# GpSimd takes two multiplications out of VectorE's decoding of the best expert pairs

## The chip, the cores and the metric

The kernel is one program on one core of a Trainium2 chip. The time is the device time of one execution in microseconds (us), taken as the median of several runs. The core has five engines with a queue of instructions each, which meet only through semaphores: TensorE (PE in the profile, its weight loads PEld), VectorE (DVE), ScalarE (ACT), GpSimd (POOL) and SyncE (SP, which only starts transfers here).

## What is computed

The kernel is one layer of a hybrid encoder (a state-space branch and a windowed attention branch, merged, then a mixture of 16384 very small experts) over 1152 tokens of width 1024. The change lies in the choice of the experts. For each token and each of 8 heads, two halves of a query are scored against 128 keys each, the best 16 of each half are kept, and the best 16 of the sums of their pairs are the experts:

```python
q = (tb @ wq).astype(jnp.float32).reshape(PEER_BLOCK, PEER_HEADS, 2, D_HALF)
s = jnp.einsum("thid,hikd->thik", q, keys)
sv, si = lax.top_k(s, PEER_TOPK)
comb = sv[:, :, 0, :, None] + sv[:, :, 1, None, :]
comb_idx = si[:, :, 0, :, None] * N_KEYS + si[:, :, 1, None, :]
...
fv, fi = lax.top_k(comb, PEER_TOPK)
eidx = jnp.take_along_axis(comb_idx, fi, axis=-1)
w = jax.nn.softmax(fv, axis=-1)
```

The kernel must turn each place `fi` of a best pair back into the two key numbers `si` that made it. It has no gather for that on VectorE, so it compares, multiplies and sums.

## The kernel before, in words

The program is a row of phases, each in a function of its own with its own tiles and semaphores. A phase begins with a barrier of all engines (`begin`, L119 to L122) and so does the clearing of its semaphores at its end (L97 to L100). Nothing of a later phase starts before the slowest engine of the one before has finished.

The phase in question is `phase_picks` (L1539 to L1814). It handles 9 tiles of 128 tokens (NT = 9), 8 heads (PH = 8) and two halves of a head (HALVES = 2), so 16 periods. In a period TensorE multiplies the tokens by one block of the query weights (`queries`, L1612), turns 8 blocks of 128 experts each (`turn_experts`, L1624, a second job that lays the expert rows out for a later phase, with a load by SP at L1594 and a store by ScalarE at L1687 for each of 128 blocks), and halfway through it multiplies the queries of the period before by the keys (`scores`, L1633). ScalarE rounds the query weights (L1670), copies queries (L1675, L1676), expert rows (L1684) and scores (L1692) out of PSUM. GpSimd has nothing to do in this phase.

VectorE goes through `head` (L1773) once for each head i, in program order:

1. `best_sums(i - 1)`, L1742: the 50 candidate sums of the head before, and their best 16 (`top16`, L1515).
2. `rest_of_weights(i + 1, 0)`, L1731: the low part of the next head's query weights for half 0, for which TensorE waits.
3. `best_of_half(i, 0)`, L1733: it waits for ScalarE's copy of the scores (L1692), then the best 16 of 128 scores.
4. `keys_of_best(i - 1)`, L1754: the decoding, below.
5. `rest_of_weights(i + 1, 1)`, L1731, the same for half 1; then `best_of_half(i, 1)`.

After the eighth head come `best_sums` and `keys_of_best` once more (L1802, L1803), so there are eight decodings, and then the softmax of the best sums (L1805 to L1814), after which the phase ends.

The decoding works on `hot`, a tile of 128 partitions by 9 x 16 x 16 = 2304 numbers, which lies in the tile `pk_area` (so the profile calls it). Twice in each decoding VectorE makes a comparison into `hot` (L1760, L1769), multiplies it in place by a small tile that is spread over it (L1761 by `delta`, L1770 by the key numbers `idx_f`) and sums it over its last axis (L1762, L1771). `pk_area` also holds the replaced scores and the candidate sums of the steps around, so there is one `hot` only. Each of these steps waits for the one before by a semaphore: `ch.link` (L84) issues an instruction and then waits for it, `ch.step` issues it alone.

Of the kernel before, what the change touches and what calls it, by code (L numbers as in the profile page):

```python
# [11 lines left out]
P = 128  # L12
# [5 lines left out]
NT = T // P  # L18
# [26 lines left out]
PH, TOPK = 8, 16  # L45
# [10 lines left out]
ALU = mybir.AluOpType  # L56
# [3 lines left out]
START = 1  # L60
# [1478 lines left out]
def phase_picks(nc, io, per, scr, hd, hg, picks, at, share):  # L1539
# [9 lines left out]
    with ExitStack() as ctx:  # L1549
# [16 lines left out]
        ps, pst = pb("pk_ps", [P, HALVES, 3, 512]), pb("pk_pst", [P, 2, 512])  # L1566
        k_in, w_hi, w_lo, mm, q_r, sc_mm, sc_r, done = (sem("pk_" + n, HALVES) for n in ("kin", "whi", "wlo", "mm", "qr", "scmm", "scr", "done"))
        chain, e_in, e_out, out_r, w_in = (sem("pk_" + n) for n in ("chain", "ein", "eout", "outr", "win"))
        tr, copied, ru_out = sem("pk_tr", 2), sem("pk_copied", 2), sem("pk_ruout", 2)
        ru_in, ru_turned, ru_st = (sem("pk_" + n, RING) for n in ("ruin", "ruturned", "rust"))  # L1570
        block = begin(nc, ctx)
# [7 lines left out]
        @block.sync  # L1579
        def _(sp):  # L1580
            def load_weights(n, s, first=False):
                if not first:
                    sp.wait_ge(w_lo[1 - s], (n if s == 0 else n + 1) + START)
                sp.dma_start(w[:], io["w_query"][ds(n * 2 + s, 1)].rearrange("m p k c -> p (m k) c")).then_inc(w_in, 16)

            def load_keys(n, s):
                sp.wait_ge(sc_mm[s], n + START)
                sp.dma_start(keys[:, s], io["keys"][ds(n * 2 + s, 1)].rearrange("m d k -> d (m k)")).then_inc(k_in[s], 16)

            def load_experts(n, s, first, end):  # L1590
                for k in range(first, end):
                    j, e, m = tile_of(n, s, k)
                    sp.wait_ge(ru_turned[e], m * 2 + START)
                    sp.dma_start(raw_u[:, e], io["expert_u"][ds(j, 1)].rearrange("e p k c -> p (e k) c")).then_inc(ru_in[e], 16)  # L1594

            def period(n, s, more):
                load_experts(n, s, 0, RING)
                if more:
                    load_weights(n + s, 1 - s)
                load_keys(n, s)  # L1600
                load_experts(n, s, RING, TURNS)

            load_weights(0, 0, True)
            with sp.Fori(0, PH - 1) as n:
                for s in range(HALVES):
                    period(n, s, True)
            period(PH - 1, 0, True)
            period(PH - 1, 1, False)
# [57 lines left out]
        def _(act):  # L1666
# [53 lines left out]
            for e in range(RING):  # L1720
                act.wait_ge(ru_st[e], N_KEYS // RING * 16 + START)

        @block.vector
        def _(dve):
            v = nc.vector
            wide = lambda x: x.to_broadcast([P, NT, TOPK, TOPK])
            all_tiles = lambda x: x.unsqueeze(1).to_broadcast([P, NT, TOPK])

            def rest_of_weights(n, s):
                dve.wait_ge(w_hi[s], n + 1 + START)  # L1730
                v.tensor_tensor(w2[1][:, s], w[:], w2[0][:, s].bitcast(F32), ALU.subtract).then_inc(w_lo[s], 1)  # L1731

            def best_of_half(ch, i, s):  # L1733
                dve.wait_ge(sc_r[s], i + 1 + START)
                ch.link(v.memset(area[:, 0, 0:1], NEG))
                top16(v, ch, val[:, s], idx[:, s], spare, score[:, s], range(NT))

            def keep_keys(i, s):
                v.tensor_copy(idx_f[:, s], idx[:, s]).then_inc(done[s], 1)
                dve.wait_ge(done[s], i + 1 + START)  # L1740

            def best_sums(ch, i):  # L1742
                a = 0
                while a < TOPK:
                    rows = WIDTHS.count(WIDTHS[a])
                    w_ = WIDTHS[a]
                    cells = comb[:, :, FIRST[a]:FIRST[a] + rows * w_].rearrange("p t (a b) -> p t a b", b=w_)
                    ch.step(v.tensor_tensor(cells, val[:, 0, :, a:a + rows].unsqueeze(3).to_broadcast([P, NT, rows, w_]),
                                            val[:, 1, :, 0:w_].unsqueeze(2).to_broadcast([P, NT, rows, w_]), ALU.add))
                    a += rows  # L1750
                ch.wait()
                top16(v, ch, best, best_at, spare[:, :, 0:CAND], comb, range(NT))

            def keys_of_best(ch, i):  # L1754
                kept = lambda n: out[:, n, :, ds(i, 1)].rearrange("p t h k -> p t (h k)")
                ch.step(v.tensor_copy(kept(2), best[:]))
                ch.step(v.tensor_copy(row_at[:], best_at[:]))
                ch.link(v.scalar_tensor_tensor(out=steps[:, :, 1:], in0=all_tiles(starts[:]), scalar=float(N_KEYS), in1=idx_f[:, 0], op0=ALU.mult, op1=ALU.add))
                ch.step(v.tensor_tensor(delta[:], steps[:, :, 1:], steps[:, :, 0:TOPK], ALU.subtract))
                ch.link(v.tensor_tensor(hot, wide(row_at[:].unsqueeze(3)), wide(starts[:].unsqueeze(1).unsqueeze(1)), ALU.is_ge))  # L1760
                ch.link(v.tensor_tensor(hot, hot, wide(delta[:].unsqueeze(2)), ALU.mult))  # L1761
                ch.link(v.tensor_reduce(code[:], hot, AX.X, ALU.add))  # L1762
                ch.link(v.tensor_copy(code_u[:], code[:]))
                ch.step(v.tensor_scalar(place_u[:, 0], code_u[:], N_KEYS - 1, None, ALU.bitwise_and))
                ch.link(v.tensor_scalar(place_u[:, 1], code_u[:], 7, None, ALU.logical_shift_right))
                ch.step(v.tensor_copy(kept(0), place_u[:, 0]))
                ch.link(v.tensor_copy(place[:], place_u[:, 1]))
                ch.link(v.tensor_tensor(place[:], row_at[:], place[:], ALU.subtract))
                ch.link(v.tensor_tensor(hot, wide(place[:].unsqueeze(3)), wide(iota.unsqueeze(1).unsqueeze(1)), ALU.is_equal))  # L1769
                ch.link(v.tensor_tensor(hot, hot, wide(idx_f[:, 1].unsqueeze(2)), ALU.mult))  # L1770
                ch.link(v.tensor_reduce(kept(1), hot, AX.X, ALU.add))  # L1771

            def head(i, before, more):  # L1773

                ch = Steps(dve, chain)
                if before is not None:
                    best_sums(ch, before)
                if more:
                    rest_of_weights(i + 1, 0)
                best_of_half(ch, i, 0)  # L1780
                if before is not None:
                    keys_of_best(ch, before)
                keep_keys(i, 0)
                if more:
                    rest_of_weights(i + 1, 1)
                best_of_half(ch, i, 1)
                keep_keys(i, 1)
                ch.link(v.memset(area[:, 0, 0:1], NEG))
                dve.sem_clear(chain)
                dve.sem_inc(chain, START)  # L1790

            for a in range(TOPK):
                v.memset(starts[:, a:a + 1], float(FIRST[a]))
            v.memset(steps[:, :, 0:1], 0.0)
            for s in range(HALVES):
                rest_of_weights(0, s)
            head(0, None, True)
            with dve.Fori(1, PH - 1) as i:
                head(i, i - 1, True)
            head(PH - 1, PH - 2, False)  # L1800
            ch = Steps(dve, chain)
            best_sums(ch, PH - 1)  # L1802
            keys_of_best(ch, PH - 1)  # L1803
            sums = out[:, 2].rearrange("p t h k -> p (t h) k")
            ch.link(v.tensor_copy(den[:], sums[:, :, 0:1].rearrange("p m k -> p (m k)")))  # L1805
            v.tensor_tensor(sums, sums, den[:].unsqueeze(2).to_broadcast([P, NT * PH, TOPK]), ALU.subtract).then_inc(e_in, 1)
            dve.wait_ge(e_out, 1 + START)
            ch.link(v.tensor_reduce(den[:], sums, AX.X, ALU.add))
            ch.link(v.reciprocal(den[:], den[:]))
            v.tensor_tensor(sums, sums, den[:].unsqueeze(2).to_broadcast([P, NT * PH, TOPK]), ALU.mult).then_inc(out_r, 1)  # L1810
            gathered = lambda n: out[:, n, DT:NT].rearrange("p t h k -> p (t h k)")
            v.scalar_tensor_tensor(out=at[:].rearrange("p t j -> p (t j)"), in0=gathered(1), scalar=float(N_KEYS), in1=gathered(0), op0=ALU.mult, op1=ALU.add)
            dve.wait_ge(out_r, 1 + START)
            v.tensor_copy(share[:].rearrange("p t j -> p (t j)"), gathered(2))  # L1814
# [651 lines left out]
```

## Time and profile before

| what | value |
|---|---|
| median of 3 runs | 5301.94 us (5300.33 to 5302.54) |
| the profiled execution, its own time | 5307.53 us |
| its span, first to last instruction | 5305.7 us |
| mean granted clock of TensorE | 0.93 |
| busy over the span: PE, DVE, ACT, POOL | 87%, 68%, 34%, 29% |
| `phase_picks` in the trace | about 2521 to 3010 us |

The profile is one execution. It lies 5.6 us (0.1%) above the median of the runs, and 1.8 us of it lie outside the span. A busy share is a mean over all phases, which have different limits; the phase of the change has to be read by itself. In the rows, an engine's name with a q behind it is its queue: register work, waits and starts of transfers, which do not count as busy. A bracket at the end of a row of a timeline says how long the engine was idle ahead of it, and for whom.

### The profile page before, as it was taken

The numbers are of one execution on the slowest core, as the hardware profiler recorded it, in microseconds if no ns is written. First come the engines' busy times: TensorE is split into PE (matmuls) and PEld (weight loads), VectorE is DVE, ScalarE is ACT, GpSimd is POOL, SyncE is SP. The second block draws the span as 40 slices with busy tenths as digits, with TensorE's granted clock in tenths as the row PEclk, the third lists the DMA queues.
The fourth block names the chain that finished last, engine by engine and source line by source line (L and its number), as shares of the span: only waits on it lengthen the run. The fifth ranks groups of instructions, "written<-read, shape, count | busy, mean of one in ns | idle before, by whom it ended". The sixth has DMA issues, their size and how long they took to land. (4 is left out here: it accounts for less than half of the span.)

```text
span 5305.7 us, 83850 instructions
## 1 busy us (share of the span) xinstructions
PE 4605.5 (87%) x28787; PEld 4251.3 (80%) x28787; DVE 3586.0 (68%) x6877; ACT 1782.4 (34%) x3697; POOL 1526.5 (29%) x1356
## 2 busy tenths in 40 slices
PE   5999999788887969874888376999999999999995
PEld 3999999677775649873887366999999999999994
DVE  3011555454554641234599997999999999999997
ACT  3111333323232641111444394333333333333332
POOL 0000000111110000000000002777777777777773
PEclk8999999888887889997999798999999999999997
DMA  3332222222222232342999157999999999999995
GB/s 134 126 135 84 83 89 89 113 105 104 105 105 73 53 114 92 134 150 83 357 351 334 68 197 248 358 366 364 368 361 362 371 362 362 367 363 365 369 361 197
DMA packets 349645, 1170.31 MB, mean 221 GB/s; under 512 B 40000, under 2 KB 91328, under 8 KB 342080
## 3 DMA queue, kind: packets, MB, share of 16 engines
q0 software_dynamic: 147456, 536.94, 27.2%
q1 hardware_dynamic: 159328, 483.07, 25.6%
q10 hardware_dynamic: 42720, 148.52, 7.3%
q8 instruction: 76, 1.25, 0.1%
q14 instruction: 65, 0.53, 0.0%
HBM read 971.20 MB, written 197.46 MB: 220 GB/s over the span
## 5 line engine op out<-in xcount | busy, mean ns | idle before, releaser
L2027 POOL DMA_INDIRECT ex_vr<-in_expert_v,ex_at x512 | 655.2, 1280 | 229.8 <-issue 152.8
L2025 POOL DMA_INDIRECT ex_ur<-scr_u_rows,ex_at x512 | 594.2, 1161 | 312.0 <-DVE ex_ur L2202 131.5
L2210 DVE SCALAR_TENSOR_TENSOR ex_acc_rows<-ex_vr,ex_wt,ex_acc_rows 128x1024 f32<-128x1024 f32 x512 | 649.5, 1278 | 42.7 <-ACT ex_wt L2130 21.1
L2202 DVE SCALAR_TENSOR_TENSOR ex_ur<-ex_ur,h_rows 128x1024 f32<-128x1024 f32 x512 | 619.5, 1219 | 16.2 <-DMA ex_ur<-scr_u_rows,ex_at 15.8
L2019 POOL COPY ex_at<-picked_at 128x4 uint32 x128 | 71.1, 555 | 1633.4 <-POOLq L121 1633.0
L897 POOL TENSOR_TENSOR sd_cts<-sd_cT,sd_ea 128x512 f32<-128x512 f32 x72 | 92.3, 1282 | 1524.0 <-ACT sd_ea L855 1524.0
L2037 PE MATMUL ex_ps<-hd_hi,ex_u_hi 128*128 128x320 f32 x2048 | 471.0, 311 | 30.4 <-DVE ex_u_lo L2176 27.6
L2037 PE MATMUL ex_ps<-hd_lo,ex_u_hi 128*128 128x320 f32 x2048 | 467.9, 310 | 0.0
L2037 PE MATMUL ex_ps<-hd_hi,ex_u_lo 128*128 128x320 f32 x2048 | 467.9, 310 | 0.0
L2128 ACT ACTIVATE ex_gel<-ex_dot 128x1 f32<-128x1 f32 x512 | 103.9, 203 | 998.9 <-DVE ex_ur L2202 862.5
L447 DVE TENSOR_TENSOR pr_w_lo<-pr_w,pr_w_hi 128x1024 fp32r<-128x1024 f32 x58 | 71.1, 1225 | 508.6 <-ACT pr_w_hi L443 508.6
L2057 PE MATMUL ex_pv<-ex_g_hi,ex_v_hi 128*128 128x320 f32 x1024 | 328.1, 320 | 52.0 <-DVE ex_acc L2196 27.7
L2037 PEld LDWEIGHTS ex_ps<-hd_hi,ex_u_hi 128*128 128x128 f32 x2048 | 343.2, 189 | 37.2 <-DVE ex_u_lo L2176 27.8
L2037 PEld LDWEIGHTS ex_ps<-hd_lo,ex_u_hi 128*128 128x128 f32 x2048 | 344.1, 189 | 0.0
L2037 PEld LDWEIGHTS ex_ps<-hd_hi,ex_u_lo 128*128 128x128 f32 x2048 | 343.6, 188 | 0.0
L311 PE MATMUL pr_ps<-h_hi,pr_w_hi 128*128 128x384 f32 x1392 | 318.6, 336 | 0.9 <-DVE pr_vd L518 0.9
L2057 PE MATMUL ex_pv<-ex_g_hi,ex_v_lo 128*128 128x320 f32 x1024 | 317.1, 310 | 0.0
L2057 PE MATMUL ex_pv<-ex_g_lo,ex_v_hi 128*128 128x320 f32 x1024 | 317.1, 310 | 0.0
L311 PE MATMUL pr_ps<-h_hi,pr_w_lo 128*128 128x384 f32 x1392 | 316.4, 334 | 0.0
L311 PE MATMUL pr_ps<-h_lo,pr_w_hi 128*128 128x384 f32 x1392 | 316.3, 334 | 0.0
L2057 PEld LDWEIGHTS ex_pv<-ex_g_hi,ex_v_hi 128*128 128x128 f32 x1024 | 193.3, 189 | 78.9 <-DVE ex_acc L2196 41.9
L311 PEld LDWEIGHTS pr_ps<-h_hi,pr_w_hi 128*128 128x128 f32 x1392 | 247.6, 188 | 4.6 <-issue 4.6
(381 smaller groups left out, 11394.5 us busy)
## 6 DMA issues: line engine op xcount, KB each, us to landing
pk_raw_u<-in_expert_u SPq DMA_DIRECT2D x128, 512.0 KB
scr_u_rows<-pk_rows_u ACTq DMA_DIRECT2D x128, 512.0 KB, 6.2
ex_u<-in_expert_u SPq DMA_DIRECT2D x128, 512.0 KB
ex_v<-in_expert_v SPq DMA_DIRECT2D x128, 512.0 KB
scr_gate<-gt_stage SPq DMA_DIRECT2D x10, 4096.0 KB
ex_gate<-scr_gate SPq DMA_DIRECT2D x32, 1280.0 KB
pr_w<-in_w_main SPq DMA_DIRECT2D x58, 512.0 KB, 4.5
scr_xbc<-pr_out ACTq DMA_DIRECT2D x32, 576.0 KB
```

The source lines that it names most:

```text
L311: last = nc.tensor.matmul(ps[:, c, 0:CW], w[a][:, k], x[b][:, k, c * CW:(c + 1) * CW], start=(k == 0 and (a, b) == SPLIT[0]), stop=(k == k ...
L447: nc.vector.tensor_tensor(w2[1][:, s], w[:, s], w2[0][:, s].bitcast(F32), ALU.subtract).then_inc(w_lo[s], 1)
L897: nc.gpsimd.tensor_tensor(cts[:, q], cT[:, s, at].unsqueeze(1).to_broadcast([P, R, P]), ea[:, q], ALU.mult).then_inc(cts_r[q], 1)
L2019: nc.gpsimd.tensor_copy(at_now[:, h], at[:, :, ds(b * 2 + h, 1)].rearrange("p s j -> p (s j)")).then_inc(now_r, 1)
L2025: nc.gpsimd.indirect_dma_start(out=ur[:, s], out_offset=None, in_=scr["u_rows"], in_offset=by).then_inc(ur_in[s], 16)
L2027: nc.gpsimd.indirect_dma_start(out=vr[:, s], out_offset=None, in_=io["expert_v"].rearrange("j i d -> (j i) d"), in_offset=by).then_inc(vr_ ...
L2037: last = nc.tensor.matmul(ps[:, c, 0:HW], u2[x][:, e, k], hd[y][:, k, c * HW:(c + 1) * HW], start=(k == 0 and (x, y) == SPLIT[0]), stop=(k ...
L2057: last = nc.tensor.matmul(pv[:, 0:HW], v2[x][:, e, d * P:(d + 1) * P], g2[y][:, r, e, c * HW:(c + 1) * HW], start=(e == 0 and (x, y) == SP ...
L2128: nc.scalar.activation(gel[:, m:m + 1], dot[:, m:m + 1], ACT.Gelu_apprx_tanh).then_inc(gel_r, 1)
L2202: v.scalar_tensor_tensor(out=ur[:, s], in0=ur[:, s], scalar=1.0, in1=rows[:, s], op0=ALU.mult, op1=ALU.mult, accum_out=dot[:, m:m + 1]).th ...
L2210: v.scalar_tensor_tensor(out=acc_g[:, s], in0=vr[:, s], scalar=wt[:, m:m + 1], in1=acc_g[:, s], op0=ALU.mult, op1=ALU.add).then_inc(row_r[ ...
```

## The change

A new GpSimd program is added to the phase. In each of eight turns it waits for VectorE's first comparison and multiplies `hot` by `delta` in place, then waits for the second comparison and multiplies `hot` by the key numbers. VectorE's two multiplications are gone; ahead of each of its two sums it waits for GpSimd. Two semaphores, `hot_r` (VectorE to GpSimd) and `hot_w` (back), count the steps. The multiplied tiles, their sizes and the order of VectorE's other steps stay as they are.

```diff
+        hot_r, hot_w = sem("pk_hot"), sem("pk_hotw")
...
+        @block.gpsimd
+        def _(pool):
+            wide = lambda x: x.to_broadcast([P, NT, TOPK, TOPK])
+            with pool.Fori(0, PH) as i:
+                pool.wait_ge(hot_r, i * 2 + 1 + START)
+                nc.gpsimd.tensor_tensor(hot, hot, wide(delta[:].unsqueeze(2)), ALU.mult).then_inc(hot_w, 1)
+                pool.wait_ge(hot_r, i * 2 + 2 + START)
+                nc.gpsimd.tensor_tensor(hot, hot, wide(idx_f[:, 1].unsqueeze(2)), ALU.mult).then_inc(hot_w, 1)
...
-                ch.link(v.tensor_tensor(hot, wide(row_at[:].unsqueeze(3)), wide(starts[:].unsqueeze(1).unsqueeze(1)), ALU.is_ge))
-                ch.link(v.tensor_tensor(hot, hot, wide(delta[:].unsqueeze(2)), ALU.mult))
+                dve.wait_ge(hot_w, i * 2 + START)
+                ch.wait()
+                v.tensor_tensor(hot, wide(row_at[:].unsqueeze(3)), wide(starts[:].unsqueeze(1).unsqueeze(1)), ALU.is_ge).then_inc(hot_r, 1)
+                dve.wait_ge(hot_w, i * 2 + 1 + START)
                 ch.link(v.tensor_reduce(code[:], hot, AX.X, ALU.add))
...
-                ch.link(v.tensor_tensor(hot, wide(place[:].unsqueeze(3)), wide(iota.unsqueeze(1).unsqueeze(1)), ALU.is_equal))
-                ch.link(v.tensor_tensor(hot, hot, wide(idx_f[:, 1].unsqueeze(2)), ALU.mult))
+                v.tensor_tensor(hot, wide(place[:].unsqueeze(3)), wide(iota.unsqueeze(1).unsqueeze(1)), ALU.is_equal).then_inc(hot_r, 1)
+                dve.wait_ge(hot_w, i * 2 + 2 + START)
                 ch.link(v.tensor_reduce(kept(1), hot, AX.X, ALU.add))
```

## Rows read from the trace of the kernel before

**Rows 1.** The page, its first line.

```profile
span 5305.7 us, 83850 instructions
```

**Rows 2.** Windows: stretch, length, busy time (x instructions) of each engine, clock, DMA.

```profile
2728.00:2779.00 51.00, 43.52 (x291) 40.09 (x290) 48.93 (x235) 21.52 (x37) 0.00 (x0) 0.93 0.91 332
```

**Rows 3.** Waits between 2520 and 3012 us: total us, times, longest us.

```profile
PEld pk_pst L1662 <- DVE pk_out L1810: 66.0, 1, 66.0
...
DVE pk_area L1735 <- ACT pk_score L1692: 10.1, 3, 5.2
...
DVE pk_area L1748 <- DVEq L1789: 4.1, 8, 0.7
```

**Rows 4.** Timeline of DVE around the first decoding: start us, us, instruction.

```profile
2615.37 0.06 DVE L1735 MEMSET pk_area<- 128x1 f32 x1 [1.26 <-ACT pk_score L1692]
...
2627.58 2.55 DVE L1760 TENSOR_TENSOR pk_area<-pk_row_at,pk_starts 128x2304 f32<-128x2304 f32 x1
```

**Rows 5.** Timeline of DVE, the last of the eight decodings.

```profile
2981.27 2.55 DVE L1760 TENSOR_TENSOR pk_area<-pk_row_at,pk_starts 128x2304 f32<-128x2304 f32 x1
...
2986.45 2.55 DVE L1762 TENSOR_REDUCE pk_code<-pk_area 128x144 f32<-128x2304 f32 x1
...
2990.54 2.56 DVE L1769 TENSOR_TENSOR pk_area<-pk_place,late_const 128x2304 f32<-128x2304 f32 x1
...
2995.72 2.55 DVE L1771 TENSOR_REDUCE pk_out<-pk_area 128x144 f32<-128x2304 f32 x1
```

**Rows 6.** Line L897: ns min/median/max, first and last start us.

```profile
L897 POOL TENSOR_TENSOR sd_cts<-sd_cT,sd_ea x72: 1258/1269/1548, 954.8 to 1615.4; 128x512 f32<-128x512 f32 x72
L897 POOLq MODIFY_POOL_CONFIG  x8: 11/11/11, 954.6 to 1480.9; - x8
```

**Rows 7.** Timeline of POOL at the start of the expert phase.

```profile
3249.85 0.18 POOL L2020 COPY ex_share<-picked_share 128x4 f32 x1
3251.08 1.14 POOL L2025 DMA_INDIRECT ex_ur<-scr_u_rows,ex_at  x1 [1.06 <-issue]
```

**Rows 8.** Groups of instructions on POOL, whole span: busy us, mean ns, idle before.

```profile
L2020 POOL COPY ex_share<-picked_share 128x4 f32 x128 | 119.7, 935 | 0.0
L897 POOL TENSOR_TENSOR sd_cts<-sd_cT,sd_ea 128x512 f32<-128x512 f32 x72 | 92.3, 1282 | 1524.0 <-ACT sd_ea L855 1524.0
```

**Rows 9.** Timeline of ACT and POOL, the first two multiplications of L897.

```profile
953.80 0.60 ACT L855 ACTIVATE sd_ea<-sd_psA 128x512 f32<-128x512 f32 x1
...
954.75 1.26 POOL L897 TENSOR_TENSOR sd_cts<-sd_cT,sd_ea 128x512 f32<-128x512 f32 x1 [954.28 <-ACT sd_ea L855]
...
957.82 0.60 ACT L855 ACTIVATE sd_ea<-sd_psA 128x512 f32<-128x512 f32 x1
...
958.50 1.27 POOL L897 TENSOR_TENSOR sd_cts<-sd_cT,sd_ea 128x512 f32<-128x512 f32 x1 [2.49 <-ACT sd_ea L855]
```

**Rows 10.** Timelines of DVE and of ACT: low weights, scores copied, scores read.

```profile
2750.77 1.23 DVE L1731 TENSOR_TENSOR pk_w_lo<-pk_w,pk_w_hi 128x1024 fp32r<-128x1024 f32 x1
...
2773.84 0.06 DVE L1735 MEMSET pk_area<- 128x1 f32 x1
...
2766.77 1.12 ACT L1692 COPY pk_score<-pk_ps 128x1152 f32<-128x1152 f32 x1 [1.32 <-PE pk_ps L1638]
```

**Rows 11.** Queue work of POOL ahead of the phase: its 39 additions to semaphores.

```profile
L114 POOLq EVENT_SEMAPHORE  x39: 17/17/17, 2517.8 to 2520.7; - x39
```

**Rows 12.** Waits of POOL, whole span: total us, times, longest us.

```profile
POOL ex_vr L2027 <- issue: 152.8, 449, 3.8
```

**Rows 13.** Windows behind TensorE's wait for the low weights; columns as in rows 2.

```profile
2745.00:2752.00 7.00, 1.08 (x9) 0.80 (x7) 6.75 (x6) 2.25 (x4) 0.00 (x0) 0.92 0.97 362
2752.00:2755.00 3.00, 2.95 (x9) 2.65 (x10) 2.92 (x18) 0.00 (x0) 0.00 (x0) 0.50 0.62 195
2755.00:2758.00 3.00, 3.00 (x14) 2.82 (x13) 3.00 (x25) 1.17 (x2) 0.00 (x0) 0.55 0.08 25
...
2768.00:2774.00 6.00, 6.00 (x45) 5.55 (x44) 5.76 (x49) 2.41 (x5) 0.00 (x0) 1.00 0.94 335
```

## The prediction

> **What bounds the kernel now.** The span is 5305.7 us and the execution 5307.53 us [rows 1]; the sum below is made against that execution and then put on the median of the runs, 5301.94 us, which lies 5.6 us lower. I read the windows of the phase first, then its waits, then VectorE's timeline. The window shows one turn of `head` in the middle of the phase: VectorE is busy 48.93 of 51 us, TensorE 43.52, ScalarE 21.52, GpSimd not at all, and the DMA engines have a share of 0.91 [rows 2]. Two resources are nearly full, so the waits must decide. TensorE waits 66.0 us in one piece for VectorE's last product, near the phase's end: whatever TensorE and the transfers do, they are long done when VectorE ends [rows 3]. VectorE's own waits, seen from the other side, are small: for ScalarE's scores 10.1 us in three pieces, of which the last one (1.26 us at 2615.37) lies ahead of the first decoding at 2627.58, and 4.1 us in eight pieces for its own queue at the turn of the loop [rows 3, 4]. So from the first decoding on VectorE waits for nobody, and each us added to a decoding moves the end of the phase, and through the barrier the end of the kernel, by one us.
>
> **What the change takes away.** In the last decoding the first comparison ends at 2981.27 + 2.55 = 2983.82, and the sum starts at 2986.45: 2.63 us for the multiplication and two hand-overs within VectorE. For the second it is 2995.72 - 2993.10 = 2.62 us. Both are what a 128x2304 instruction of this kind takes (2.56 us for L1769) and 0.03 us on each side [rows 5]. Away go 5.25 us in each decoding, 42 us in eight.
>
> **What it adds: GpSimd's multiplication.** No row shows GpSimd on 2304 elements. The nearest is its multiplication of 128x512 in L897, with a broadcast operand too: median 1.269 us [rows 6]. To stretch it by 4.5 I need its fixed part. The same engine's copy of 4 elements took 0.18 us at the start of the expert phase [rows 7], so 508 elements more cost 1.269 - 0.18 = 1.09 us, 2.14 ns each, and 2304 elements cost 0.18 + 2300 x 2.14 ns = 5.11 us. From above: with no fixed part, 1.269 x 4.5 = 5.71 us, and if the slowest of the 72 (1.548 us) were the rule, 6.97 us [rows 6]. From below: over the whole expert phase the copy has a mean of 0.935 us [rows 8]; were that the fixed part, 0.66 ns would remain per element, and 2304 would cost 2.45 us. I take 5.11 us, because the 0.18 us copy ran just ahead of the first indirect transfer [rows 7], as GpSimd is in this phase, without transfers to prepare; a third of the way to the lower end (a fixed part of 0.44 us) would still mean 4.27 us.
>
> **What it adds: the hand-overs.** To GpSimd: in L897 ScalarE ended at 957.82 + 0.60 = 958.42 and GpSimd started at 958.50, 0.08 us; but the first one took from 954.40 to 954.75, 0.35 us [rows 9], with the instruction MODIFY_POOL_CONFIG in it, which the trace has eight times, from 954.6 on, in a loop of four turns [rows 6]. I take 0.35 us for the first multiplication of each turn, 0.08 us for the second. Back to VectorE no row shows: from below it is 0.03 us as between VectorE's own instructions [rows 5], from above the 1.05 us from the end of GpSimd's copy (3250.03) to its transfer that uses it (3251.08), with that transfer's own preparation in it [rows 7]. I take 0.1 us, near GpSimd's own 0.08 us, as it is one semaphore too.
>
> **A rule against the change, weighed.** The first multiplication behind MODIFY_POOL_CONFIG began 0.15 us after it (954.6, 954.75) and took 1.26 us, like the rest [rows 6, 9], so I count only the 0.27 us above. The Trainium skill, GPSIMD Engine Reference, section 2.1 (Instruction dispatch), says that the first call of a freshly loaded GpSimd kernel also pays some 6 us of loading, 5.95 us between MODIFY_POOL_CONFIG and the first instruction, with no row of its own. By that the sum would be eight times 5.95 - 0.27, 45 us more than mine. The first rows of L897 speak against it.
>
> **What is queued behind the wait.** VectorE stands still while GpSimd multiplies, because there is one `hot`, and its next instruction is the sum of it; nothing is moved into the gap, so no access of the two engines collides either. Behind the sum stand `keep_keys`, which lets ScalarE take new scores, and the low weights of half 1, for which TensorE already waits. TensorE's wait grows, and its later work is pushed back by the same time as VectorE's; the price is nothing as long as the scores come in time. In the turn of [rows 10] the low weights are done at 2752.00, the scores are copied at 2767.89, and VectorE reads them at 2773.84: 5.95 us to spare, and the decoding does not lie between these two points, so the spare time stays. Transfers only get more time. Three waits per decoding on VectorE's queue cost nothing if they are decoded while the engine is busy; at a whole hand-over of 0.08 us [rows 9] each they would be 1.9 us, which the range takes. Two more semaphores are set ahead of the barrier: 39 take 2.9 us [rows 11], so two take 0.15 us.
>
> **The sum.** First multiplication: 0.35 + 5.11 + 0.1 = 5.56 us instead of 2.63, +2.93. Second: 0.08 + 5.11 + 0.1 = 5.29 instead of 2.62, +2.67. Together 5.60 us, eight times 44.8 us, and 0.15 us: +45 us. A profiled execution like that of before would come to 5352.5 us; on the median it is **5347 us**, 0.85% slower.
>
> **Rivals.** *GpSimd is as fast as VectorE here* (the other side). If most of the 1.269 us were fixed, with 2.45 us per multiplication, the decoding would gain and lose almost nothing: 2 x 2.45 + 0.63 - 5.25 = +0.28 us, eight times 2.2 us, 5304 us. It decides at 2.97 us per multiplication, where the loss reaches 0.2% (10.6 us), about what a measurement of this kernel can tell from no change. For it speaks the 0.935 us mean of a 4-element copy [rows 8]; against it that the same copy takes 0.18 us when GpSimd is not preparing transfers [rows 7]. Under 1.65 us it would even be faster by 0.2%, which no row supports. *GpSimd's code is fetched anew in each turn.* The longest pause of GpSimd for which the profile names no other engine is 3.8 us [rows 12]; instead of 0.27 us in each of eight turns it gives 28 us more, 5375 us. By the rule of the Trainium skill above it would be 5392 us. *A new wait for the scores.* TensorE comes out of its wait for the low weights at the lower clock: after 1.08 us of work in 7 us the granted clock is 0.50, then 0.55 (1.2 GHz for most of it), 9 + 14 matmuls in 6 us, while later 45 run in 6 us at 1.00 (2.4 GHz) [rows 13]. The wait will be longer by 5.6 us. If the lower clock then lasted until the scores, the 75 matmuls from 2758 to 2768 (at 45 in 6 us) would take 19.6 us instead of 10, 9.6 us more, of which 5.95 us are spare; 3.7 us in seven turns is 26 us, 5373 us. Against it: the clock is down after this wait already, and comes back within 6 us of work.
>
> **How the numbers follow.** The forecast gets 0.88, the equal GpSimd 0.05, the code fetch 0.04, the wait for scores 0.03. The forecast's own range: down to 4.27 us per multiplication, 16 x 0.84 = 13 us less, 5333 us; up to 5.71 us (10 us more) with 0.8 us for the way back instead of 0.1 (11 us more), 5368 us. It leaves out the rivals (0.12) and some of the ends, together under 0.2, so this is the range. Slower 0.95, and of the equal GpSimd 0.04 within 0.2% and 0.01 faster.
>
> **What would show it.** In the profile after: 16 multiplications on POOL in this phase at about 5.1 us, 4.3 to 5.7; VectorE idle about 5.5 and 5.3 us ahead of each sum, put down to POOL, 87 us in all; a decoding longer by 5.6 us; no VectorE wait for `pk_score` beyond those at the start; TensorE's wait for the low weights of half 1 longer by 5.6 us. Wrong: POOL under 3 us, or VectorE waiting for scores in every turn, or pauses of POOL of several us ahead of the first multiplication of a turn.

## The result and the profile after

The changed kernel takes 5351.68 us (median of 4 runs, 5347.0 to 5357.66) where the kernel before takes 5302.24 us (4 runs); the ratio is 1.0089 with an interval of 1.0075 to 1.0104, which is some 47 us slower (the medians lie 49 us apart). The forecast was 5347 us.

The profiled execution has a span of 5345.2 us, 39.5 us more than [rows 1], and that sum hides two parts. The phase of the picks, from VectorE's first `memset` to its last copy, grew from 484.3 us (2521.16 to 3005.47) to 529.9 us (2521.61 to 3051.47): 45.6 us. The expert phase, which the change does not touch, was 5.9 us shorter in this execution (1996.7 us between 3295.72 and 5292.46, 2002.6 us between 3249.71 and 5252.35 before). Executions of one and the same code differ by that much: the phase itself begins between 2517.7 and 2532.7 us in the ten profiles, with the same code ahead of it. So below I compare the phase by itself wherever a few us matter.

GpSimd's new work, from the groups of instructions over the whole span of the kernel after (busy us, mean ns | idle before, and for whom):

```profile
L1729 POOL TENSOR_TENSOR pk_area<-pk_area,pk_delta 128x2304 f32<-128x2304 f32 x8 | 40.9, 5108 | 1287.7 <-DVE pk_area L1772 1287.7
L1731 POOL TENSOR_TENSOR pk_area<-pk_area,pk_idx_f 128x2304 f32<-128x2304 f32 x8 | 40.4, 5046 | 54.7 <-DVE pk_area L1781 54.7
```

Each multiplication takes 5.05 to 5.11 us in the mean. The last decoding, from the timelines of VectorE and GpSimd of the kernel after, answers to [rows 5]:

```profile
3021.82 0.31 DVE L1769 TENSOR_TENSOR pk_delta<-pk_steps 128x144 f32<-128x144 f32 x1
3022.23 2.56 DVE L1772 TENSOR_TENSOR pk_area<-pk_row_at,pk_starts 128x2304 f32<-128x2304 f32 x1
3024.87 5.03 POOL L1729 TENSOR_TENSOR pk_area<-pk_area,pk_delta 128x2304 f32<-128x2304 f32 x1 [26.82 <-DVE pk_area L1772]
3029.94 2.55 DVE L1774 TENSOR_REDUCE pk_code<-pk_area 128x144 f32<-128x2304 f32 x1 [5.14 <-POOL pk_area L1729]
...
3034.03 2.56 DVE L1781 TENSOR_TENSOR pk_area<-pk_place,late_const 128x2304 f32<-128x2304 f32 x1
3036.66 5.03 POOL L1731 TENSOR_TENSOR pk_area<-pk_area,pk_idx_f 128x2304 f32<-128x2304 f32 x1 [6.76 <-DVE pk_area L1781]
3041.73 2.55 DVE L1783 TENSOR_REDUCE pk_out<-pk_area 128x144 f32<-128x2304 f32 x1 [5.14 <-POOL pk_area L1731]
```

VectorE's comparison ends at 3024.79, GpSimd starts 0.08 us later, and VectorE's sum starts 0.04 us after GpSimd's end: 5.15 us stand where 2.63 us stood. The bracket says the same from VectorE's side. The waits of the phase, kernel after (total us, times, longest us):

```profile
PEld pk_pst L1663 <- DVE pk_out L1822: 76.4, 1, 76.4
...
PE pk_ps L1620 <- DVE pk_w_lo L1741: 69.9, 7, 11.0
...
DVE pk_out L1783 <- POOL pk_area L1731: 42.0, 8, 5.4
DVE pk_code L1774 <- POOL pk_area L1729: 41.8, 8, 5.3
...
DVE pk_area L1745 <- ACT pk_score L1693: 11.5, 3, 5.2
...
DVE pk_area L1772 <- DVE pk_delta L1769: 0.5, 1, 0.5
```

Against [rows 3] VectorE has two large new lines, 83.8 us of waiting for GpSimd, a small one for `delta` (more on it below), and no new wait for scores: three, as before, all at the start. TensorE waits longer at the end (76.4 instead of 66.0 us) and for the low weights (69.9 us in seven waits; 34.6 us in six before). For one such turn the windows of the kernel after answer to [rows 13], with its columns:

```profile
2770.00:2773.00 3.00, 1.84 (x6) 1.75 (x7) 2.95 (x11) 0.00 (x0) 0.00 (x0) 0.50 0.19 48
2773.00:2776.00 3.00, 3.00 (x14) 2.70 (x13) 2.97 (x24) 0.58 (x1) 0.00 (x0) 0.51 0.39 149
2776.00:2779.00 3.00, 3.00 (x22) 2.79 (x22) 2.97 (x20) 1.39 (x3) 0.00 (x0) 1.00 0.50 106
```

and the timelines of VectorE and ScalarE of that turn to [rows 10]:

```profile
2769.88 1.23 DVE L1741 TENSOR_TENSOR pk_w_lo<-pk_w,pk_w_hi 128x1024 fp32r<-128x1024 f32 x1
...
2792.96 0.06 DVE L1745 MEMSET pk_area<- 128x1 f32 x1
...
2785.49 1.12 ACT L1693 COPY pk_score<-pk_ps 128x1152 f32<-128x1152 f32 x1 [1.32 <-PE pk_ps L1639]
```

TensorE starts again at 2771.1 after 10.8 us of waiting (6.0 us in the turn of [rows 13]), works at the lower of its two levels (1.2 GHz) for about 5 us, and is at 1.00 (2.4 GHz) from 2776 on, as after the shorter wait of before. The scores are there at 2786.61, 6.35 us before VectorE reads them (5.95 us before the change). The longer wait costs nothing here, and in no turn does VectorE wait for scores.

### The profile page after: what moved, and what is told of

Same layout as the page of the kernel before. It is cut to its first block and busy times, and to the rows that moved or that the text cites. A ratio compares the mean times of both kernels' runs of the same rounds, so it can differ in the third digit from the quotient of the medians.

```text
span 5345.2 us, 83911 instructions
## 1 busy us (share of the span) xinstructions
PE 4603.2 (86%) x28787; PEld 4250.8 (80%) x28787; DVE 3544.9 (66%) x6861; ACT 1782.0 (33%) x3697; POOL 1604.2 (30%) x1372
## 5 line engine op out<-in xcount | busy, mean ns | idle before, releaser
L897 POOL TENSOR_TENSOR sd_cts<-sd_cT,sd_ea 128x512 f32<-128x512 f32 x72 | 92.2, 1281 | 1525.3 <-ACT sd_ea L855 1525.3
L1729 POOL TENSOR_TENSOR pk_area<-pk_area,pk_delta 128x2304 f32<-128x2304 f32 x8 | 40.9, 5108 | 1287.7 <-DVE pk_area L1772 1287.7
## 6 DMA issues: line engine op xcount, KB each, us to landing
scr_gate<-gt_stage SPq DMA_DIRECT2D x10, 4096.0 KB, 13.7
```

Source lines behind the costliest of these rows:

```text
L897: nc.gpsimd.tensor_tensor(cts[:, q], cT[:, s, at].unsqueeze(1).to_broadcast([P, R, P]), ea[:, q], ALU.mult).then_inc(cts_r[q], 1)
L1729: nc.gpsimd.tensor_tensor(hot, hot, wide(delta[:].unsqueeze(2)), ALU.mult).then_inc(hot_w, 1)
```

## The experiments

The theory was that VectorE stands still while GpSimd works, and that nothing covers it. Each kernel was timed beside the kernel before on the same chip (medians 5306.85 us for e1 to e4, 5305.96 us for e5 to e8). The phase's length in the profiled execution, taken as above, stands beside the times. An edit is shown against the changed kernel, or against the version that its text names; `...` marks a cut.

| kernel | median us | ratio to before (interval) | phase us |
|---|---|---|---|
| before | 5306.85, 5305.96 | | 484.3 |
| e1_first_only | 5326.52 | 1.0040 (1.0027 to 1.0054) | 507.0 |
| e2_one_tile | 5278.79 | 0.9949 (0.9935 to 0.9962) | 459.8 |
| e3_cover | 5303.72 | 0.9993 (0.9984 to 1.0002) | 476.6 |
| e4_split | 5323.07 | 1.0035 (1.0021 to 1.0049) | 501.6 |
| e5_weights_first | 5283.70 | 0.9960 (0.9947 to 0.9973) | 461.8 |
| e6_order_only | 5304.42 | 0.9999 (0.9990 to 1.0007) | 482.5 |
| e7_last_alone | 5272.76 | 0.9944 (0.9932 to 0.9956) | 450.9 |
| e8_split_sum | 5299.55 | 0.9992 (0.9984 to 1.0001) | 478.9 |

**e1_first_only.**

```diff
-                nc.gpsimd.tensor_tensor(hot, hot, wide(idx_f[:, 1].unsqueeze(2)), ALU.mult).then_inc(hot_w, 1)
...
+                ch.link(v.tensor_tensor(hot, hot, wide(idx_f[:, 1].unsqueeze(2)), ALU.mult))
```

> GpSimd does the first multiplication of each decoding only, VectorE the second again. Theory (VectorE stands still for GpSimd's 5.05 to 5.15 us and the hand-overs instead of 2.63 us, and nothing covers it): 8 x 2.57 us and 8 x 0.2 us for the comparison that now waits for delta, +22 us against the kernel before, near 5324 us; VectorE's wait ahead of the first sum 5.2 us, none ahead of the second. Rival (the two waits together push TensorE so late that something else is waited for, so that the loss is not the sum of two like parts): less than 15 us.

Measured: 19.7 us more in the medians, 22.7 us more in the phase, and a wait for GpSimd ahead of the first sum only (41.8 us in eight). The loss is the sum of two like parts.

**e2_one_tile.**

```diff
-                nc.gpsimd.tensor_tensor(hot, hot, wide(delta[:].unsqueeze(2)), ALU.mult).then_inc(hot_w, 1)
+                nc.gpsimd.tensor_tensor(hot[:, 0:1], hot[:, 0:1], wide(delta[:, 0:1].unsqueeze(2)), ALU.mult).then_inc(hot_w, 1)
...
```

> GpSimd multiplies one of the nine tiles (128x256 instead of 128x2304); the other eight are not multiplied at all, so the place numbers of these tiles are not decoded. Theory (duration grows with the elements, 2.10 ns each by 1.269 us for 512 and 5.03 us for 2304): 0.73 us per multiplication, 0.85 us with both hand-overs instead of 2.63 us, 8 x (2 x -1.78 + 0.2) = -27 us against the kernel before, near 5275 us. Rival (much of GpSimd's time is fixed or is hand-over): over 1.5 us per multiplication and less than 15 us gained. Rival (VectorE is not what sets the phase's end, transfers or TensorE are): no gain, and waits of VectorE for scores.

Measured: 28 us less in the medians, 24.5 us less in the phase. The two rows of GpSimd's multiplications (columns as above):

```profile
L1731 POOL TENSOR_TENSOR pk_area<-pk_area,pk_idx_f 128x256 f32<-128x256 f32 x8 | 5.8, 729 | 54.7 <-DVE pk_area L1781 54.7
L1729 POOL TENSOR_TENSOR pk_area<-pk_area,pk_delta 128x256 f32<-128x256 f32 x8 | 5.8, 727 | 1292.4 <-DVE pk_area L1772 1292.4
```

0.73 us for 256 elements, as expected, so GpSimd's fixed part is small; and a shorter decoding shortens the phase about one for one, so VectorE does set the phase's end, and keeps setting it some 25 us below the kernel before. As it leaves out most of the work of these steps, this kernel is no version to use.

**e3_cover.** If standing still is the loss, work between comparison and sum should remove it. `hot` gets a tile of its own (the search area is cut to 128 columns to make room), and the decoding is cut into three pieces around the searches:

```diff
+                if before is not None:
+                    first_compare(ch, before)
                 best_of_half(ch, i, 0)
                 if before is not None:
-                    keys_of_best(ch, before)
+                    second_compare(ch, before)
                 keep_keys(i, 0)
                 if more:
                     rest_of_weights(i + 1, 1)
                 best_of_half(ch, i, 1)
+                if before is not None:
+                    last_sum(ch, before)
                 keep_keys(i, 1)
```

> GpSimd does both multiplications, in a tile of their own, and VectorE searches the best keys of a half (some 11 us) between each comparison and its sum; the last decoding, behind the last head, has no cover. Theory (the loss is VectorE's standing still, not GpSimd's slowness): 7 x -5.2 us for the multiplications gone from VectorE's queue, +5 us for the last decoding, -30 us against the kernel before, near 5272 us, and no wait for GpSimd except two in the last decoding. Rival (the engines collide in the memory port when they work at once): the searches that run beside GpSimd get longer, by up to its 10 us per decoding, 5300 to 5340 us. Rival (TensorE and the transfers bound the turn next, the transfers with a share of 0.91 of 52.8 us): turns of about 48 us or more and waits for scores, a gain under 20 us.

Measured: 3 us less, which is no measurable gain; the theory's 30 us did not come. VectorE's waits for GpSimd are gone but for the last decoding's two, as expected, and yet the time is not. The timelines of VectorE and GpSimd in one turn of e3_cover show where it went:

```profile
2737.91 2.56 DVE L1787 TENSOR_TENSOR pk_hots<-pk_place,late_const 128x2304 f32<-128x2304 f32 x1
...
2740.55 5.08 POOL L1731 TENSOR_TENSOR pk_hots<-pk_hots,pk_idx_f 128x2304 f32<-128x2304 f32 x1 [12.82 <-DVE pk_hots L1787]
2740.65 6.05 DVE L1741 TENSOR_TENSOR pk_w_lo<-pk_w,pk_w_hi 128x1024 fp32r<-128x1024 f32 x1
```

The low weights of half 1, 1.23 us in [rows 10], take 6.05 us: they begin 0.10 us after GpSimd's multiplication and end 1.07 us after its end (2745.63). In all six turns they take 6.02 to 6.12 us. It looks like busy time, not like a wait, and no row of the waits shows it. The searches beside GpSimd are not longer. Their groups in e3_cover (144 of each, a part of them beside GpSimd):

```profile
L1521 DVE FIND_INDEX8 pk_idx<-pk_val,pk_score 128x8 uint32<-128x128 f32 x144 | 41.0, 285 | 0.0
L1522 DVE MATCH_REPLACE8 pk_area<-pk_val,pk_score 128x128 f32<-128x128 f32 x144 | 39.8, 276 | 0.0
```

Before the change they take 284 and 275 ns. The 54 and 47 of them that ran beside GpSimd take 0.28 us too. So the rival of the collision holds, but for one kind of instruction only: the low weights read two tiles, a search reads one (the eight values of `pk_val` that its row also names have a MATCH_VALUE_LOAD of 128x8 ahead of it, 72 to 82 ns, with a row of its own).

**e4_split.**

```diff
                 dve.wait_ge(hot_w, i * 2 + START)
-                ch.wait()
-                v.tensor_tensor(hot, wide(row_at[:].unsqueeze(3)), wide(starts[:].unsqueeze(1).unsqueeze(1)), ALU.is_ge).then_inc(hot_r, 1)
+                ch.link(v.tensor_tensor(hot, wide(row_at[:].unsqueeze(3)), wide(starts[:].unsqueeze(1).unsqueeze(1)), ALU.is_ge))
+                dve.sem_inc(hot_r, 1)
+                ch.link(v.tensor_tensor(hot[:, 0:SHARED], hot[:, 0:SHARED], some(delta[:, 0:SHARED].unsqueeze(2)), ALU.mult))
                 dve.wait_ge(hot_w, i * 2 + 1 + START)
```

> Each multiplication is split: VectorE takes six of nine tiles (128x1536), GpSimd three (128x768), at the same time. Theory (no collision): GpSimd 1.81 us and 0.12 us for the hand-overs, VectorE 1.76 us, so 1.95 us instead of 2.63 us, 16 x -0.68 = -11 us against the kernel before, near 5291 us. Rival (the two engines take turns at the memory, both read two operands): up to 1.76 + 1.81 us in place of 2.63 us, +15 us, near 5317 us, with VectorE's or GpSimd's instruction visibly longer.

Measured: 16 us more, 17.3 us in the phase: the rival. Timelines of GpSimd and VectorE in e4_split:

```profile
2744.02 1.82 POOL L1730 TENSOR_TENSOR pk_area<-pk_area,pk_delta 128x768 f32<-128x768 f32 x1 [42.71 <-DVEq L1774]
2744.03 3.42 DVE L1775 TENSOR_TENSOR pk_area<-pk_area,pk_delta 128x1536 f32<-128x1536 f32 x1
```

Both start together; GpSimd, first by 0.01 us, is not held up (1.82 us, expected 1.81), and VectorE's takes 3.42 us in place of 1.76: the two follow one another. All sixteen pairs are like this one (3.40 to 3.44 us).

**e8_split_sum** is the same split with GpSimd beside the sum, which reads one tile; its edit against e4_split:

```diff
-                dve.sem_inc(hot_r, 1)
                 ch.link(v.tensor_tensor(hot[:, 0:SHARED], hot[:, 0:SHARED], some(delta[:, 0:SHARED].unsqueeze(2)), ALU.mult))
+                dve.sem_inc(hot_r, 1)
+                ch.step(v.tensor_reduce(code[:, 0:SHARED], hot[:, 0:SHARED], AX.X, ALU.add))
                 dve.wait_ge(hot_w, i * 2 + 1 + START)
-                ch.link(v.tensor_reduce(code[:], hot, AX.X, ALU.add))
+                ch.link(v.tensor_reduce(code[:, SHARED:], hot[:, SHARED:], AX.X, ALU.add))
```

> As e4_split, but VectorE multiplies its six tiles first and GpSimd its three beside VectorE's sum of those six, which reads one tile; then VectorE sums the other three. Theory (only instructions with two tiles to read are held up): comparison 2.55, multiplication 1.76, sum of six tiles 1.7 beside GpSimd's 1.82 and its hand-overs, sum of three tiles 0.9 us, 7.2 us in place of 7.8 us per half of a decoding, -10 us against the kernel before. Rival (any instruction of VectorE is held up beside GpSimd's multiplication): the sum of six tiles takes 3.4 us, +17 us against the kernel before.

Measured: the time is not clearly below the kernel before (0.9992, 0.9984 to 1.0001), but it is far from the rival's +17 us, and the instructions decide. Timelines of VectorE and GpSimd in e8_split_sum:

```profile
2747.26 1.76 DVE L1774 TENSOR_TENSOR pk_area<-pk_area,pk_delta 128x1536 f32<-128x1536 f32 x1
2749.16 1.83 POOL L1730 TENSOR_TENSOR pk_area<-pk_area,pk_delta 128x768 f32<-128x768 f32 x1 [41.19 <-DVEq L1775]
2749.17 1.75 DVE L1776 TENSOR_REDUCE pk_code<-pk_area 128x96 f32<-128x1536 f32 x1
```

Alone, the same multiplication of VectorE takes 1.76 us. The sum right beside GpSimd takes 1.75 us, in all sixteen cases. No run shows that sum alone; as the multiplication loses 0.80 us from 2304 to 1536 elements (2.56 to 1.76), an estimate for it is 2.55 - 0.80 = 1.75 us. The gap of 0.15 us between multiplication and sum, with the signal to GpSimd in it, eats part of the expected 10 us.

**e5_weights_first**, against e3_cover:

```diff
+                if more:
+                    rest_of_weights(i + 1, 1)
                 if before is not None:
                     second_compare(ch, before)
                 keep_keys(i, 0)
-                if more:
-                    rest_of_weights(i + 1, 1)
                 best_of_half(ch, i, 1)
```

> As e3_cover, but the low weights of half 1 are made ahead of the second comparison, so that only the searches, which read one tile, run beside GpSimd. Theory (an instruction of VectorE that reads two tiles stands still until GpSimd's multiplication is done; one that reads a single tile does not): the low weights take 1.23 us again instead of 6.05 us, in six turns -29 us against e3_cover, near 5275 us where the kernel before is at 5305 us. Rival (the low weights were long for another reason, such as the weights arriving late or the transfers' traffic): they stay long or VectorE waits for their high part, within 5 us of e3_cover. Rival (transfers or TensorE bound the turn at about 48 us): waits for scores, a gain of less than 15 us.

Measured: 22 us less than the kernel before. Against e3_cover it is 14.8 us less in the phase, and 19 us by the medians (each against its kernel before), of 29 us expected. The low weights, by line of e5_weights_first (ns min/median/max):

```profile
L1741 DVE TENSOR_TENSOR pk_w_lo<-pk_w,pk_w_hi x16: 1224/1226/1227, 2526.4 to 2877.8; 128x1024 fp32r<-128x1024 f32 x16
```

All sixteen are short again, so the collision was the cause of the long ones. The rest went into a wait; of e5_weights_first and then of e3_cover, the waits of VectorE in the phase:

```profile
DVE pk_w_lo L1741 <- ACT pk_w_hi L1671: 56.5, 7, 22.9
```

```profile
DVE pk_w_lo L1741 <- ACT pk_w_hi L1671: 42.8, 4, 21.9
```

That is 13.7 us more of waiting for ScalarE's high weights, and 29 - 13.7 leaves the 15 us. Of these, 9.6 us lie in three waits behind the first decoding, where the earlier place now comes ahead of the high weights; 4.1 us lie in the four waits ahead of it, which every kernel has (46.9 us here, 42.8 in e3_cover, 45.6 before).

**e6_order_only** is e3_cover with its two multiplications put back on VectorE:

```diff
-                v.tensor_tensor(hot, wide(row_at[:].unsqueeze(3)), wide(starts[:].unsqueeze(1).unsqueeze(1)), ALU.is_ge).then_inc(hot_r, 1)
+                ch.link(v.tensor_tensor(hot, wide(row_at[:].unsqueeze(3)), wide(starts[:].unsqueeze(1).unsqueeze(1)), ALU.is_ge))
+                ch.link(v.tensor_tensor(hot, hot, wide(delta[:].unsqueeze(2)), ALU.mult))
...
```

> The order of steps and the tile of its own of e3_cover, with both multiplications on VectorE and GpSimd left idle. Theory (order and tile are worth nothing by themselves): the kernel before within 5 us, low weights 1.23 us everywhere. Rival (the order itself costs or gains, by when TensorE gets its weights): 10 us or more either way.

Measured: no difference from the kernel before, in the time (0.9999) and within 2 us in the phase. The order of e3_cover and a tile of its own are worth nothing by themselves.

**e7_last_alone**, against e5_weights_first; with `True` VectorE multiplies by itself:

```diff
-            with pool.Fori(0, PH) as i:
+            with pool.Fori(0, PH - 1) as i:
...
-            first_compare(ch, PH - 1)
-            second_compare(ch, PH - 1)
-            last_sum(ch, PH - 1)
+            first_compare(ch, PH - 1, True)
+            second_compare(ch, PH - 1, True)
+            last_sum(ch, PH - 1, True)
```

> As e5_weights_first, but VectorE multiplies by itself in the last decoding, where no search covers GpSimd. Theory: -5 us against e5_weights_first, near 5270 us, no wait of VectorE for GpSimd left. Rival (the end of the phase is set by something else once VectorE is shorter): no difference from e5_weights_first.

Measured: 5272.76 us, 10.9 us less than e5_weights_first in the phase and 33 us less than the kernel before (0.9944, 0.9932 to 0.9956). The expected 5 us are in it (the two waits of 5.1 us in the last decoding give way to multiplications of 2.6 us); another 4 us lie in VectorE's waits for ScalarE's high weights, 52.3 us here after 56.5 us, and 1.5 us in those for the first scores; why these are shorter stays open. The order of this version with all multiplications left on VectorE was not run, so it is not excluded that this order gains something by itself. The sum leaves little for it: against the kernel before 37.5 us of multiplications are gone, `delta` costs 1.3 us, the high weights 6.7 us more and the first scores 2.9 us less, which makes 32.4 of the 33.4 us by which the phase is shorter. This version leaves nothing out and beats both kernels, the one before by 0.56% and, by the two ratios (0.9944 and 1.0089), the changed one by 1.4%.

## Why the prediction was right, and where it was off

The forecast of 5347 us lies 4.7 us below the median, with the sign and the mechanism it named; its terms for the phase sum to +45 us, and the phase grew by 45.6 us. That the two lie within 1 us of each other is luck in part: GpSimd's waits were put 3 us too high and what goes away 0.7 us too low, and an overlooked wait and a chance difference, 4.4 us together, made up for it.

- **The bound** held: VectorE sets the phase's end; e1_first_only and e2_one_tile moved it up and down with the length of the decoding. The list of VectorE's waits left out the largest, though: 45.6 us in four for ScalarE's high weights (L1731 waiting for L1670). They end by 2586.03, ahead of the first decoding at 2627.58, so the conclusion stood; in e5_weights_first the same wait came back.
- **What goes away** was put at 42 us, read from the last decoding. In the six turns of the loop the second sum of the kernel before starts 2.74 us behind its comparison, not 2.62, so it is 42.7 us.
- **GpSimd's multiplication** was put at 5.11 us and takes 5.05 to 5.11 us. The estimate of a small fixed part held: 0.73, 1.27, 1.82 and 5.03 us for 256, 512, 768 and 2304 elements are 2.10 ns for each element and 0.19 us. The lower end was worked out a little high: with a fixed part of 0.44 us it is 4.19 us, not 4.27, which moves the end of the range by some 1 us.
- **The hand-over to GpSimd** was wrong for the first multiplication of a turn: 0.08 us, not 0.35. MODIFY_POOL_CONFIG is found eight times in the kernel after too, all in L897; the new loop has none. That is 2.2 us of the sum. The rule on loading in the Trainium skill, GPSIMD Engine Reference, section 2.1, was weighed there and rightly set aside: no pause of 6 us stands between a comparison and its multiplication.
- **The way back** was put at 0.1 us. It is 0.04 us in the last decoding; ahead of the second sum in a turn of the loop it is 0.16 us (2766.86 to 2767.02), but the 0.12 us between the two stood there before the change too. All waits for GpSimd are 83.8 us instead of the 87 us foreseen, and a turn of the loop is 5.3 us longer (58.17 instead of 52.83 us), not 5.6.
- **A wait was overlooked.** The prediction let the three added waits on VectorE's queue cost nothing. But with one of them the first comparison waits for `delta` (the `ch.wait()` ahead of it; in the kernel before a wait came only behind the comparison). Before, it followed `delta` at once, as this row of VectorE's timeline shows beside the first of [rows 5]:

```profile
2981.05 0.31 DVE L1759 TENSOR_TENSOR pk_delta<-pk_steps 128x144 f32<-128x144 f32 x1
```

  0.22 us from start to start before, 0.41 us after (3021.82 to 3022.23): 0.19 us more in seven decodings and 0.55 us more in the seventh, 1.9 us in all. In e4_split and e8_split_sum, which wait for GpSimd there too but leave out this `ch.wait()`, it is 0.22 to 0.23 us in every decoding.
- **What makes up 45.6 us:** 83.8 us of waits less 42.7 us of multiplications, 41.1 us; 1.9 us for `delta`; and 2.5 us that arose ahead of the first decoding, in VectorE's waits for ScalarE there (46.8 us for high weights and 11.5 us for scores, 45.6 and 10.1 us before). No step of the change explains these 2.5 us, and they are within the scatter: in the six profiles with the same order of steps there (before, after, e1, e2, e4, e8) the first comparison starts 106.4 to 109.1 us behind the phase's start. Without them the forecast of the phase would be some 2 us too high. The runs scatter by more.
- **The rivals** fell: GpSimd is at 5.05 us, not under 2.97; no pause of several us for code stands in a turn; the scores came in time, as TensorE's clock was down after the shorter wait already and came back as quickly.

## What to carry to other kernels

Giving an instruction to a slower engine helps only if the first engine has something else to do meanwhile: ask first what it does between handing over and needing the result, and if that is nothing, the change costs the difference of the two durations. If there is something, ask what it reads: GpSimd's multiplication runs free beside VectorE's searches and sums, and in turn with its two-operand arithmetic, where the loss shows as a longer instruction and not as a wait. Here the same two multiplications on GpSimd are worth +47 us with nothing beside them and -22 us beside the searches (e5_weights_first, with a tile of their own); with the last decoding, which nothing covers, given back to VectorE it is -33 us (e7_last_alone).

## What the runs showed of the hardware

That VectorE's two-operand instructions stop for GpSimd was not expected to this degree. An instruction of 1.23 us took 6.05 us in e3_cover, 4.82 us more, where 4.98 us of GpSimd's multiplication were left; one of 1.76 us took 3.42 us in e4_split, 1.66 us more, where 1.81 us were left. The sum of 1.75 us and the searches were untouched.

The Trainium skill, SBUF — State Buffer, section "Who interferes with whom", states it as a rule: a VectorE instruction with two inputs in the on-chip memory contends with a GpSimd instruction that reads it, the one that issues second is held until the first is done, and a reduction is free. The traces agree on the first and the last point; on the second they agree as far as it was tried, with GpSimd's instruction ahead by 0.1 us in e3_cover and by 0.02 us or less in e4_split. What happens when VectorE's instruction is first by a clear margin was not tried.
